# The forget gate's projection as full-precision matmuls on four column groups, in place of a padded weight tile

**Profile.** One profiled execution on the slowest core, in us unless ns is written; L12 is line 12 of the kernel. 1 busy time (PEld: TensorE's weight loads), 2 busy tenths in 40 slices (PEclk: granted clock), 3 DMA queues, 4 the chain that ended last, 5 costly groups with the idle time before them and its releaser, 6 DMA issues.

```text
span 1071.1 us, 16359 instructions; the slowest of 8 cores (1062.6 to 1071.1 us)
## 1 busy us (share of the span) xinstructions
PE 991.1 (93%) x6333; PEld 664.7 (62%) x6333; DVE 816.9 (76%) x1383; ACT 590.0 (55%) x843; POOL 150.4 (14%) x254
## 2 busy tenths in 40 slices
PE   0678989999999998999998899999999999999997
PEld 0235668888788885867887543555555555556552
DVE  7274486879998887787663478888788888888888
ACT  1142146777786656223226363477777777777772
POOL 3232322222222200012335200000000000000000
PEclk9975999999999999999998987799999999999997
DMA  9999999899999886754668999999999999999992
GB/s 272 338 328 327 302 334 310 279 315 274 294 303 291 278 267 221 250 173 172 209 212 258 305 340 330 344 326 333 337 328 343 324 332 335 325 344 326 335 335 83
DMA packets 88076, 314.17 MB, mean 293 GB/s; under 512 B 12008, under 2 KB 12472, under 8 KB 87152
## 3 DMA queue, kind: packets, MB, share of 16 engines
q1 hardware_dynamic: 54112, 191.61, 54.2%
q0 software_dynamic: 33568, 121.27, 35.2%
q10 hardware_dynamic: 320, 0.26, 0.1%
HBM read 311.72 MB, written 1.38 MB: 292 GB/s over the span
## 4 chain that ended last, share of the span: by engine, by line
PE 68%; DMA 17%; DVE 9%; ACT 3%; issue 2%; POOL 1%; SPq 0%; ACTq 0%; DVEq 0%; POOLq 0%
PE psb L724 12%; PE psb L725 11%; PE psb L1369 9%; PE psb L1371 9%; PE psb L1370 9%; DMA adr<-ada 8%; PE psb L439 7%; DVE wlo L411 5%; DMA rawn<-wst 3%; ACT whi L405 2%; DMA pg<-cv,idx 2%; DMA rawx<-wst 2%; PE psb L939 2%; PE psb L1440 1%; PE psb L1435 1%
## 5 line engine op out<-in xcount | busy, mean ns | idle before, releaser
L411 DVE TENSOR_TENSOR wlo<-raw,whi 128x1024 fp32r<-128x1024 f32 x95 | 115.2, 1222 | 68.6 <-ACT whi L405 68.2
L439 PE MATMUL psb<-adr,scT 128*32 128x512 f32 x768 | 108.6, 669 | 49.2 <-DMA adr<-ada 43.8
L424 POOL DMA_DIRECT2D adr<-ada x192 | 101.5, 536 | 370.4 <-PE psb L439 332.7
L405 ACT ACTIVATE whi<-raw 128x1024 fp32r<-128x1024 f32 x95 | 100.4, 1060 | 73.4 <-DMA raw<-wst 49.3
L411 DVE TENSOR_TENSOR wlo<-rawx,whi 128x1024 fp32r<-128x1024 f32 x100 | 117.9, 1221 | 9.9 <-ACT whi L405 9.7
L724 PE MATMUL psb<-xhi,whi 128*128 128x256 f32 x400 | 122.3, 306 | 0.0
L725 PE MATMUL psb<-xlo,whi 128*128 128x264 f32 x400 | 114.4, 286 | 0.0
L725 PE MATMUL psb<-xhi,whi 128*128 128x264 f32 x400 | 114.0, 285 | 0.0
L725 PE MATMUL psb<-xhi,wlo 128*128 128x264 f32 x400 | 113.8, 285 | 0.0
L724 PE MATMUL psb<-xhi,wlo 128*128 128x256 f32 x400 | 112.9, 282 | 0.0
L724 PE MATMUL psb<-xlo,whi 128*128 128x256 f32 x400 | 112.8, 282 | 0.0
(11 more groups left out here) (322 smaller groups left out, 1952.3 us busy)
## 6 DMA issues: line engine op xcount, KB each, us to landing
adr<-ada POOLq DMA_DIRECT2D x192, 512.0 KB, 10.0
rawx<-wst SPq DMA_DIRECT2D x100, 512.0 KB, 19.2
raw<-wst SPq DMA_DIRECT2D x95, 512.0 KB, 9.4
rawr<-wst SPq DMA_DIRECT2D x68, 512.0 KB, 18.3
rawp<-wst SPq DMA_DIRECT2D x36, 512.0 KB, 18.5
rawn<-wst SPq DMA_DIRECT2D x24, 512.0 KB, 18.3
rawm<-wst SPq DMA_DIRECT2D x24, 512.0 KB, 19.3
xrow<-x SPq DMA_DIRECT2D x4, 1024.0 KB, 16.5
```

What stands on the lines that cost most here:

```text
L405: nc.scalar.activation(whi[W_SLOT[g]][:, :], raw[RAW_SLOT[g]][:, :], ACT.Copy).then_inc(S("w_hi"), 1)
L411: nc.vector.tensor_tensor(wlo[W_SLOT[g]][:, :], raw[RAW_SLOT[g]][:, :], whi[W_SLOT[g]][:, :].bitcast(F32), ALU.subtract).then_inc(S("w_lo" ...
L424: e.dma_start(adr[ADA_SLOT[n]][:, :, :].rearrange("p k n -> p (k n)"), a["ada"][n]).then_inc(S(f"adr{ADA_SLOT[n]}"), 16)
L439: mm = nc.tensor.matmul(ps[4][32 * j:32 * j + 32, :], scT[:, k, c0:c0 + 32], adr[ADA_SLOT[n + j // 2]][:, j % 2, :], start=k < 4 and m <= ...
```

**Starting point.**

| | us |
|---|---|
| time, median of 3 runs | 1073.95 (1073.84 to 1084.85) |
| profiled execution: time | 1072.98 |
| its span, slowest core | 1071.1 |
| spans of the 8 cores | 1062.6 to 1071.1 |
| mean granted TensorE clock of the cores | 0.958 to 0.966 |
| PE busy / DVE busy / ACT busy | 991.1 / 816.9 / 590.0 |

**Reference program.**

```python
h = _layer_norm(x) * (1 + scale1) + shift1
proj = h @ w_in
cuts = [ATT_WIDTH, 2 * ATT_WIDTH, 3 * ATT_WIDTH, 3 * ATT_WIDTH + N_ATT_HEADS]   # 1024, 2048, 3072, 3080
q, k, v, f_logit, u = jnp.split(proj, cuts, axis=-1)
logf = jax.nn.log_sigmoid(f_logit.astype(jnp.float32) + b_f.astype(jnp.float32))
att = attend(q, k, v, logf)
ssm, h_re, h_im = _s5(u, h0, a_re, a_im, log_dt, b_re, b_im, c_re, c_im, d_skip, w_glu, b_glu)
```

**Modification.** The f tile is no longer one of the weight slots: there are 26 slots of u and k tiles in place of 28 of u, k and f. The gate's weights come as an input `wf` of their own, 16 blocks of 128x32 (8 columns used, 24 zero), loaded once into a place that is free after the first modulation blocks. `f_mm` runs between the slots of the tiles 5 and 7: for every block k it multiplies the unrounded weights with xhi and xlo, both halves, in full precision, block k into the column group (output rows 32*(k%4)). `f_keep` copies the result of 128 rows to SBUF, `f_pick` adds the four groups with a selection matrix, `f_take` adds the bias as before. Six slots carry two pairs of the state-space input in place of four.

```diff
@@ -64,13 +64,16 @@
 UT, FT_, KT_ = ([c for c, x in enumerate(KINDS) if x == y] for y in "ufk")
 VT_ = range(17, 25)
 EARLY = 3
-TILES = [(c, s) for s in range(2) for c in range(EARLY)] + [(c, s) for c in range(EARLY, 17) for s in range(2)]
+TILES = [(c, s) for s in range(2) for c in range(EARLY)] + [(c, s) for c in range(EARLY, 17) for s in range(2)
+                                                            if c not in FT_]
+Q0 = len(TILES)
+Q1 = Q0 + 16
 def tile_slot(c, s):
-    return TILES.index((c, s)) if c < 17 else 50 + 2 * (c - 17) + s
-Q0, Q1 = 34, 50
-WS0 = 66
-WA0 = 82
-FF0 = 98
+    return TILES.index((c, s)) if c < 17 else Q1 + 2 * (c - 17) + s
+F_AT = tile_slot(FT_[0] + 1, 0)
+WS0 = Q1 + 16
+WA0 = WS0 + 16
+FF0 = WA0 + 16
 BLOCKS = [("up", 0), ("up", 1)]
 for _f in range(NF):
     BLOCKS.append(("down", _f))
@@ -143,7 +146,7 @@
 
 
 RAW_SLOT = [raw_slot(g) for g in range(NSLOT)]
-W_SLOT = [g % NW if g < WS0 else (g - WS0) % (NW + 1) for g in range(NSLOT)]
+W_SLOT = [(g - WS0) % NW if g < WS0 else (g - WS0) % (NW + 1) for g in range(NSLOT)]
 W_BEFORE = ring_use(W_SLOT)[1]
 RAW_COUNT, RAW_BEFORE = ring_use(RAW_SLOT)
 def ada_plan():
@@ -173,7 +176,7 @@
 NB3 = 4
 XU_MORE = 0
 PAIRS = {}
-for _g in list(range(2 * EARLY, Q0)) + [9, 17, 22, 28]:
+for _g in list(range(2 * EARLY, Q0)) + [8, 17, 20, 23, 26, 29]:
     PAIRS[_g] = PAIRS.get(_g, 0) + 1
 PAIRS = {g: range(sum(PAIRS[x] for x in PAIRS if x < g), sum(PAIRS[x] for x in PAIRS if x <= g)) for g in PAIRS}
 
@@ -312,7 +315,10 @@
         ulo = at("ulo", [P, NR_], ulo0, F32R)
         u3 = [at(f"u3{i}", [96, NR_], R0 + 66112 + 2080 * i, F32R) for i in range(2)]
         B3 = [at(f"B3{i}", [96, 2, P], R0 + 70272 + 1024 * i, F32R) for i in range(NB3)]
-        lt = [at(f"lt{i}", [H, NR_], R0 + 16384 + 2080 * (5 + i)) for i in range(3)]
+        lt0 = R0 + 16384 + 2080 * 5
+        lt = [at(f"lt{i}", [H, NR_], lt0 + 2080 * i) for i in range(3)]
+        wf = at("wf", [P, KC, 32], lt0)
+        fsum = at("fsum", [P, NR_], lt0 + 2 * 2080)
         qrow = at("qrow", [OWN, CW], R0)
 
         pT = [at(f"pT{i}", [P, 4, P], R0 + 2048 * i) for i in range(4)]
@@ -746,12 +752,40 @@
                                 vm8[:, 4 * i:4 * i + 4].unsqueeze(2).to_broadcast([P, 4, NO]), ALU.mult)
             V.tensor_copy(uT[:, UT.index(c) % 2, SEQ:], s1[:, 256:]).then_inc(S("uf_ev"), 1)
 
+        def f_mm(e):
+
+            b = proj_bank(FT_[0])
+            tile_out(e, FT_[0] - 2)
+            e.wait_ge(S("small_in"), 96)
+            for k in range(KC):
+                rows = slice(32 * (k % 4), 32 * (k % 4) + 32)
+                for x in (xhi, xlo):
+                    st, en = x is xhi and k < 4, x is xlo and k >= KC - 4
+                    nc.tensor.matmul(ps[b][rows, 0:HALF[0]], wf[:, k, :], x[:, k, 0:HALF[0]].bitcast(F32), start=st,
+                                     stop=en)
+                    mm = nc.tensor.matmul(ps[b + 1][rows, 0:HALF[1]], wf[:, k, :], x[:, k, HALF[0]:].bitcast(F32),
+                                          start=st, stop=en)
+            mm.then_inc(S("f_t"), 1)
+
+        def f_keep(e):
+
+            e.wait_ge(S("f_t"), 1)
+            s0, s1 = proj_src(FT_[0])
+            V.tensor_copy(fsum[:, 0:HALF[0]], s0)
+            V.tensor_copy(fsum[:, HALF[0]:], s1).then_inc(S("f_sum"), 1)
+
+        def f_pick(e):
+
+            b = proj_bank(FT_[0])
+            e.wait_ge(S("f_sum"), 1)
+            nc.tensor.matmul(ps[b][0:H, 0:HALF[0]], sel32[:, 0:H], fsum[:, 0:HALF[0]], start=True, stop=True)
+            nc.tensor.matmul(ps[b + 1][0:H, 0:HALF[1]], sel32[:, 0:H], fsum[:, HALF[0]:], start=True,
+                             stop=True).then_inc(S("f_t"), 1)
+
         def f_take(e):
 
-            c = FT_[0]
-            proj_done(e, c)
-            e.wait_ge(S("small_in"), 80)
-            s0, s1 = proj_src(c)
+            e.wait_ge(S("f_t"), 2)
+            s0, s1 = proj_src(FT_[0])
             V.tensor_scalar(lg[:, 0:HALF[0]], s0[0:H, :], bfc[:, 0:1], None, ALU.add)
             V.tensor_scalar(lg[:, HALF[0]:], s1[0:H, :], bfc[:, 0:1], None, ALU.add).then_inc(S("uf_ev"), 1)
 
@@ -1620,6 +1654,10 @@
             e.dma_start(h0[:, :, :], a["h0"]).then_inc(S("small_in"), 16)
             for g in range(NSLOT):
                 w_load(e, g)
+                if g == 2 * EARLY + 1:
+                    e.wait_ge(S("ada_used"), 8 * ADA1)
+                    e.wait_ge(S("small_in"), 80)
+                    e.dma_start(wf[:, :, :], a["wf"]).then_inc(S("small_in"), 16)
                 if g == Q1 + 4:
                     tile_out(e, KT_[-1])
                     e.dma_start(o["k"], kT[:, :, O0:]).then_inc(S("k_out"), 16)
@@ -1753,9 +1791,9 @@
                             v_keep(e, c - VT_[0] - 1)
                         if c - VT_[0] in (2, 4, 6):
                             v_store(e, (c - VT_[0]) // 2 - 1)
-                if s == tile_slot(FT_[0], 1):
+                if s == F_AT:
                     f_exp(e)
-                if s == tile_slot(FT_[0], 1) + 1:
+                if s == F_AT + 1:
                     f_log(e)
                 if s == Q0 + 8 + 3:
                     ssm_take_sample(e)
@@ -1827,6 +1865,8 @@
 
                 if g in PAIRS and k8 in (3, 7)[:len(PAIRS[g])]:
                     ssm_in(e, PAIRS[g][k8 // 4])
+                if (g, k8) == (F_AT, 6):
+                    f_pick(e)
                 for h in range(H - 1):
                     if (g, k8) == (tile_slot(VT_[h + 1], 1), 3):
                         v_turn(e, h)
@@ -1868,6 +1908,8 @@
             ada_sum(e, ADA1 - 1)
             for c, half in TILES[EARLY:]:
                 proj_mm(e, c, half, between)
+                if (c, half) == (FT_[0] - 1, 1):
+                    f_mm(e)
             q_mm(e, 0)
             q_mm(e, 1)
             for c in VT_:
@@ -1948,17 +1990,19 @@
                         u_out(e, c)
                         if c == 0:
                             u_split(e, own, 0)
-                if s == tile_slot(FT_[0], 1):
-                    f_take(e)
+                if s == F_AT:
+                    f_keep(e)
                 for gp in PAIRS.get(s, ()):
                     tree(e, own, gp)
                     if gp % 4 == 1 and gp + 3 < GP:
                         u_split(e, own, (gp + 3) // 4)
-                if s == tile_slot(FT_[0], 1) + 1:
+                if s == F_AT:
+                    f_take(e)
+                if s == F_AT + 1:
                     f_plus(e, own)
-                if s == tile_slot(FT_[0], 1) + 2:
+                if s == F_AT + 2:
                     f_ratio(e, own)
-                if s == tile_slot(FT_[0], 1) + 3:
+                if s == F_AT + 3:
                     f_sums(e, own)
                 if s == Q1:
                     e.wait_ge(S("bu"), GP)
@@ -2044,9 +2088,7 @@
 def weight_slots(w_in, w_o, w_up, w_down):
     def tile(cols):
         return cols.reshape(2, 8, P, P).transpose(0, 2, 1, 3).reshape(2, P, SW)
-    f = np.zeros((D, P), np.float32)
-    f[:, 0:H] = w_in[:, 3 * AW:3 * AW + H]
-    tiles = [tile(f)] * len(KINDS)
+    tiles = [None] * len(KINDS)
     for i in range(8):
         tiles[UT[i]] = tile(w_in[:, 3 * AW + H + P * (7 - i):3 * AW + H + P * (7 - i) + P])
         tiles[KT_[i]] = tile(w_in[:, AW + P * i:AW + P * i + P])
@@ -2095,6 +2137,7 @@
         "dsk": v["d_skip"][0].reshape(8, P).T,
         "bglu": v["b_glu"][0].reshape(8, 8, 2, GC).transpose(1, 3, 2, 0).reshape(P, 2, 8),
         "bf": v["b_f"][0][:, None],
+        "wf": np.pad(v["w_in"][0][:, 3 * AW:3 * AW + H].reshape(KC, P, H).transpose(1, 0, 2), ((0, 0), (0, 0), (0, 24))),
         "ck": v["cache_k"][0].transpose(0, 3, 2, 1).reshape(pool * DH, H * PAGE),
         "cv": v["cache_v"][0].reshape(pool * PAGE, AW),
         "clf": v["cache_logf"][0].transpose(0, 2, 1).reshape(pool, H * PAGE),
```

**Predicted.** TensorE was taken to bound the input projection: 23 us for the new block plus 1 us for selection minus 11.5 us removed, about 12.5 us more, some given back, forecast 1085.5 us, range 1070 to 1096.

**After the run.** The edit cost 0.86% of the run time.

| | before | with the change |
|---|---|---|
| time, median of 6 runs (us) | 1074.39 (1073.84 to 1084.85) | 1086.91 (1084.05 to 1101.76) |
| ratio | | 1.0086, 95% interval 1.0046 to 1.0126 |
| profiled execution: time, span (us) | 1072.98, 1071.1 | 1084.05, 1082.2 |

The kernel became slower by 0.86%, 9.2 us of 1074. The ratio leaves disturbed executions out and the medians don't, so the medians lie further apart.

A forecast was written before the change was run, and what follows sets the result against it.

The forecast's parts named there:

- the larger chance (0.56): Whole kernel: chance 0.56 of slower by over 1%, against 0.40 for within 1% and 0.04 for faster by over 1%.
- only the last of four overlaps the next group: New block of 64 matmuls: issued in order, 16 x 3 x 0.47, about 23 us; no overlap 30, full overlap 8.
- the sum: Input projection on TensorE: 23 us block plus 1 us selection minus 11.5 us removed, about 12.5 us more on the chain.
- something to be given back by VectorE and the transfers catching up: During the long block: VectorE and transfers catch up, returning some of the added time; no size given.
- The other side: New block: queues let all four groups run together, block 8 us, time about 1071 us; no separate chance given.
- the cap: Input projection, if the block costs 8 us: DMA, close behind TensorE, limits the gain to about 3 us.

**Why the prediction was right in its outcome and wrong in two steps.**

**Bound and direction: right.** TensorE sets the pace of the tiles of u, k and f, so what the change does to it is the result. The matmuls that went are worth 11.5 us (96 at 0.12 us), and the added work is more. The prediction was 1085.5 us, 11.6 us over the 1073.95 known then; measured were 9.2 us more (0.86%, 0.46 to 1.26%). That lies under the 1% to which the larger chance (0.56) had been given, though its interval reaches beyond.

**The step that failed: in the new block of 64 full-precision matmuls, four in a row to each column group, "only the last of four overlaps the next group", 23 us.** The block measured 15.5 us. The price of one matmul was near: 0.47 us was taken for 256 columns, the trace shows 0.44 to 0.45 alone. The overlap was wrong: the last two of four ran beside the first two of the next group, so two groups were at work nearly all the time. That the order alone sets the length was shown by two runs: with the groups taken in turn the block took 7.2 us and the kernel stood at 0.16% over before (-0.04 to 0.35%); with all 16 matmuls of a group in a row it took 25.7 us and the kernel ran 17.3 us longer than that (median span of the cores, one run).

**What the sum left out: the packing.** The prediction moved the pairs of the state-space input and the modulation steps into fewer slots at no cost and expected something to be given back by VectorE and the transfers catching up. (The fewer slots are 26 for the pairs, but 28 for the modulation steps, which begin three slots earlier and had 30.) Nothing came back: from the start of the block to the q stage the changed kernel took 5.2 us longer, the block's own 5.0. And with the padded tile put back and only the new packing kept, the kernel is 0.24% slower than before (0.11 to 0.37%), 2.6 us. Much of it was located: VectorE is behind with the pairs when the q stage begins, TensorE waits 2.6 us there where it waited 1.5, and in the changed kernel on 5 of 8 cores its granted clock then is at half (1.2 GHz) for 3.4 us; the q stage took 27.7 us for 25.8, and 27.5 with the padded tile back. With only the pairs repacked the longer wait and a q stage of 27.1 us were there again; with the doubled slots moved forward both went, though the stage ahead lost 7.5 us by it (six cores, against the unmoved layout on another chip).

**The main cause.** The block of 64 full-precision matmuls and the selection take 16.5 us of the engine that sets the pace, where the two slots of the padded tile took 11.5: +5.0 us. Packing adds 2.6. That makes 7.6 of the 9.2 us; the remaining 1.6 us are within the interval (4.9 to 13.5 us), and their cause is open. In the traces TensorE came to the block 2.0 us later than to the padded tile before; it had waited 2.8 us in place of 1.4 for modulation weights (mean of 8 cores) in the slots ahead (about 137 to 164 us). The load of the gate's new weights, issued in that stretch, is a candidate, but the kernel with the padded tile and the new packing, which has no such load, waited 2.5 us there and came to its padded tile at the same 216.3 us, on another chip. No run took the load away. Nor was it separated how the 2.6 us divide between pairs and modulation steps.

**Why the number was near.** It was luck. The sum had 12.5 us for the block and the selection less the two slots, where 5.0 were measured, 7.5 too many; and it had nothing for the 4.2 us that came from elsewhere, 2.6 of them packing. Two errors of opposite sign left 1085.5 close to the measured median of 1086.9.

**The other side** was given as 8 us for the block and a time of 1071 us. The block did reach 7.2 us with another order, and the kernel was still not measurably faster than the one before. The net 3.3 us freed on TensorE are about what the packing takes (2.6); against the padded tile in the same packing the stage did get 3.1 us shorter. By these figures the packing takes most of the gain; no run shows the transfers, which the prediction had named as the cap, setting that limit.

**What to carry to other kernels.**

Small matmuls kept all four column groups busy only where consecutive ones in the program went to different groups (7.2 us; 15.5 with four in a row, 25.7 with sixteen): make the group the innermost loop, not the operand or the half. Count in full precision against split products by streaming time: here 64 against 96 matmuls was a loss in one order and a gain of 3.3 us of engine time in another. When slots are taken out of a pipeline, ask which engine did its side work in them. Here it was VectorE, near full: it was still behind when the next stage began, and TensorE waited 2.6 us for it in place of 1.5.

**What the runs showed of the hardware.**

The three orders of the 64 matmuls give a scale: one column group at a time takes 0.44 us for 256 to 264 columns in full precision, two at a time 0.45 us for a pair, four at a time 0.88 us for eight (0.44 us for four). The Trainium skill, "TensorEngine Tiling (Array Packing)", section Theoretical Speedup, puts a small dimension up to 32 at "Up to 4×". The trace agrees: 0.11 us a matmul in turns against 0.44 alone.

Matmuls on different groups don't start in program order: the fifth of the block (xhi of k=1) starts at 220.97 us by its record, the fourth (xlo of k=0, second half) only at 221.39. The Trainium skill, "TensorE: Matmul & The Clock Gate", section The mechanism, has matmuls monotone in start and end, "strict FIFO, no reordering". The records of this trace show another thing for column groups, and the measurement decides; here the third and fifth matmul started together while the fourth waited. It did not reach further ahead than that: with 16 in a row for one group the next group's first matmul started with the fifteenth, at 224.65 us, ahead of the sixteenth at 225.08, and none before it.

A wait of 2.6 us on TensorE at the start of q came with a half clock for 3.4 us on 5 of 8 cores, one of 1.5 us at the same place on none. Over all traces the clock fell in or within 1.5 us after a wait of 2.5 to 2.7 us there on 24 of 40 cores, after one of 1.5 to 1.6 us on none of 16. With the slots of two pairs moved forward, waits of 3.3 to 4.0 us among the tiles came with a half clock for 3.4 or 6.8 us on all 8 cores.
